# A trunk kernel with a mixture of experts: small loads in three groups, x normalised by ScalarE, and the work around the output projection rearranged

**Profile.** One profiled execution on the slowest core, in us unless ns is written; L12 is line 12 of the kernel. 1 busy time (PEld: TensorE's weight loads), 2 busy tenths in 40 slices (PEclk: granted clock), 3 DMA queues, 4 the chain that ended last, 5 costly groups with the idle time before them and its releaser, 6 DMA issues.

```text
span 1575.1 us, 22197 instructions
## 1 busy us (share of the span) xinstructions
PE 1493.6 (95%) x6777; PEld 1172.9 (74%) x6778; DVE 1395.5 (89%) x1176; ACT 1024.7 (65%) x837; POOL 228.5 (15%) x132
## 2 busy tenths in 40 slices
PE   1899999689999999999999999999999999999997
PEld 1455577568888888888888888888888888888874
DVE  4397787689999999999999999999999999999996
ACT  1112664257777777777777777777777777777763
POOL 1010613000111111111111111111111111111110
PEclk9898979789999999999999999999999999999999
DMA  9962432587999995899999999999999996798973
GB/s 331 416 222 81 146 140 92 191 326 304 383 371 373 378 373 201 336 357 377 377 377 364 373 377 383 384 357 377 381 380 379 367 382 253 295 376 346 377 261 120
DMA packets 80628, 499.46 MB, mean 317 GB/s; under 512 B 11475, under 2 KB 12215, under 8 KB 27261
## 3 DMA queue, kind: packets, MB, share of 16 engines
q1 hardware_dynamic: 48908, 324.85, 50.7%
q10 hardware_dynamic: 19008, 138.42, 21.9%
q0 software_dynamic: 12688, 35.89, 9.4%
HBM read 482.85 MB, written 27.54 MB: 324 GB/s over the span
## 4 chain that ended last, share of the span: by engine, by line
PE 82%; DVE 3%; ACT 1%; issue 0%; DMA 0%; DVEq 0%; ACTq 0%; POOLq 0%
PE ps L1586 31%; PE ps L1612 24%; PE ps L1589 16%; PE ps L1580 2%; PE ps L1569 2%; PE ps L1562 2%; PE ps L1437 2%; DVE arena L1056 0%; PE ps L1660 0%; PE ps L1656 0%; DVE rows L1063 0%; PE ps L1457 0%; PE ps L1652 0%; DVE w_ring L1140 0%; PE ps L1471 0%
## 5 line engine op out<-in xcount | busy, mean ns | idle before, releaser
L717 ACT ACTIVATE w_ring<-w_slots 128x2048 fp32r<-128x2048 f32 x272 | 518.1, 1917 | 229.8 <-PE ps L1589 139.8
L1140 DVE TENSOR_TENSOR w_ring<-w_slots,w_ring 128x2048 fp32r<-128x2048 f32 x272 | 616.8, 2288 | 29.5 <-ACT w_ring L717 25.4
L1586 PE MATMUL ps<-w_ring,xT 128*128 128x512 f32 x2176 | 556.2, 398 | 0.0
L1586 PEld LDWEIGHTS ps<-w_ring,xT 128*128 128x128 f32 x2176 | 406.3, 189 | 85.5 <-issue 0.6
L1612 PE MATMUL ps<-w_ring,aT 128*128 128x512 f32 x1632 | 379.0, 391 | 0.0
L1612 PEld LDWEIGHTS ps<-w_ring,aT 128*128 128x128 f32 x1632 | 303.9, 188 | 61.6
L1146 DVE TENSOR_TENSOR w_ring<-w_slots,w_ring 128x2048 fp32r<-128x2048 f32 x136 | 308.2, 2287 | 24.7 <-ACT w_ring L721 24.7
L1589 PE MATMUL ps<-w_ring,xT 128*128 128x512 f32 x1088 | 292.9, 391 | 0.7 <-DVE w_ring L1140 0.7
L721 ACT ACTIVATE w_ring<-w_slots 128x2048 fp32r<-128x2048 f32 x136 | 257.4, 1925 | 53.7 <-PE ps L1589 53.7
L1589 PEld LDWEIGHTS ps<-w_ring,xT 128*128 128x128 f32 x1088 | 205.2, 189 | 45.1 <-DVE w_ring L1140 1.1
L494 POOL DMA_INDIRECT ys_scratch<-arena,cur_out x33 | 89.7, 2717 | 829.6 <-ACT arena L712 753.7
(11 more groups left out here) (270 smaller groups left out, 1106.0 us busy)
## 6 DMA issues: line engine op xcount, KB each, us to landing
w_slots<-in_exp_w SPq DMA_DIRECT2D x260, 1024.0 KB, 11.6
w_slots<-in_exp_w ACTq DMA_DIRECT2D x132, 1024.0 KB, 6.9
w_slots<-in_w_mod SPq DMA_DIRECT2D x16, 1024.0 KB, 18.7
w_slots<-in_w_in SPq DMA_DIRECT2D x8, 1024.0 KB, 20.8
w_slots<-in_w_mod SPq DMA_DIRECT2D x16, 512.0 KB, 5.2
w_slots<-in_w_out SPq DMA_DIRECT2D x4, 1024.0 KB, 5.0
ys_scratch<-arena POOLq DMA_DIRECT2D x5, 512.0 KB, 7.4
arena<-in_x SPq DMA_DIRECT2D x1, 2048.0 KB, 15.0
```

Of the source, the lines that this page charges most:

```text
L717: nc.scalar.activation(w_ring[:, (k + off) % NRING, HI, :], w1_slots[:, k, :], ACT.Copy).then_inc(h_w1, 1)
L1140: V.tensor_tensor(w_ring[:, r, LO, :], w1_slots[:, k, :], w_ring[:, r, HI, :].bitcast(F32), ALU.subtract).then_inc(d_w1, 1)
L1586: T.matmul(ps[:, n, :], xT[:, x, k, :], w_ring[:, r, HI, 512 * n:512 * n + 512], start=False, stop=False)
```

**Old kernel.**

- time, median of 3: 1575.81 us (1574.79 to 1576.71)
- the profiled execution: 1576.91 us, span 1575.1 us
- PE busy: 1493.6 us, 95%
- DVE busy: 1395.5 us, 89%
- ACT busy: 1024.7 us, 65%
- POOL busy: 228.5 us, 15%
- DMA over the span: 499.46 MB, mean 317 GB/s
- chain of waits: PE 82%, DVE 3%, ACT 1% of the span

**Task.**

```python
cond = jax.nn.silu(c)
mod = cond @ w_mod[l] + b_mod[l]
shift1, scale1, gate1, shift2, scale2, gate2 = jnp.split(mod, 6, axis=-1)
h = _modulate(_rmsnorm(x, norm1_g[l]), shift1, scale1)
proj = h @ w_in[l]
y_conv = conformer_conv(...)      # 31-tap causal depthwise convolution
y_attn = moba_attention(...)      # 4 heads, T5 relative bias
y_pool = multiscale_pool(...)
y_sgu = spatial_gating(...)
mixed = _rmsnorm(concatenate([y_conv, y_attn, y_pool, y_sgu]) per group, mix_out_g[l])
x = x + gate1[:, None, :] * (mixed @ w_out[l])
h = _modulate(_rmsnorm(x, norm2_g[l]), shift2, scale2)
x = x + gate2[:, None, :] * moe_ffn(h, router_w[l], router_b[l], exp_w1[l], exp_b1[l], exp_w2[l], exp_b2[l])
return _rmsnorm(x, final_norm_g)
```

**Change tried.** Six parameter rows are loaded through ScalarE's queue, the relative bias, its buckets and sgu_w through GpSimd's, and three small loads stay ahead of the weights in SyncE's; each group has its own semaphore, and the turns of the parameters wait for their own group. GpSimd's row loads come later, and its skewed stores of the bias wait for all of colsT. ScalarE scales x by the reciprocal root. In the output projection the bias subtractions move from GpSimd to VectorE and the casts to other places of ScalarE's order; VectorE waits for the shift row one operation later; h2 is turned, evacuated and used by the router in halves; the last tile of h2 is stored by GpSimd. The block experts are computed one per partition and spread by one matmul, in place of a compare of 8 blocks and, inside the first expert block, of 20 and the rest.

```diff
 # SyncE: of the small loads only cst, conv_w and sgu_b stay
-            for r, name in ((R_C, "c"), (R_N1, "norm1_g"), (R_N2, "norm2_g"), (R_MIX, "mix_out_g"), (R_CB, "conv_b")):
-                n = a[name].shape[1] // P
-                sp.dma_start(parms[r:r + n, :], a[name].rearrange("l (r q) -> (l r) q", q=P)).then_inc(l_par, 16)
-            sp.dma_start(parms[R_BMOD:R_BMOD + 48, :], a["b_mod"].rearrange("l (r q) -> (l r) q", q=P)).then_inc(l_par, 16)
...
-            sp.dma_start(relb[0:NBUCK, :], a["rel_bias"]).then_inc(l_par, 16)
-            sp.dma_start(relb[NBUCK:NBUCK + 1, :], consts_d[0:1, C_ONES:C_ONES + NH]).then_inc(l_par, 16)
-            sp.dma_start(buckets, buckets_d).then_inc(l_par, 16)
-            sp.dma_start(sguw_r, a["sgu_w"].rearrange("l h i j -> i (l h) j")).then_inc(l_par, 16)
...
-                sp.wait_ge(s["v_h2"], t + 1)
-                sp.dma_start(h2_d[part(t), :], rows[:, t, :]).then_inc(st_h2, 16)
+                if t < NT - 1:
+                    sp.wait_ge(s["v_h2"], t + 1)
+                    sp.dma_start(h2_d[part(t), :], rows[:, t, :]).then_inc(st_h2, 16)
+                sp.wait_ge(s["v_x1"], t + 1)
                 sp.dma_start(x1_d[part(t), :], x1[:, t, :]).then_inc(st_x1, 16)
 # GpSimd
-            for i, name in enumerate(("conv_norm_g", "conv_norm_b", "pool_scale", "sgu_norm_g", "sgu_norm_b")):
-                pool.dma_start(lrows[:, i, :], a[name].to_broadcast([P, GW])).then_inc(l_row, 16)
...
+            pool.dma_start(relb[0:NBUCK, :], a["rel_bias"]).then_inc(l_rel, 16)
+            pool.dma_start(relb[NBUCK:NBUCK + 1, :], consts_d[0:1, C_ONES:C_ONES + NH]).then_inc(l_rel, 16)
+            pool.dma_start(buckets, buckets_d).then_inc(l_rel, 16)
+            pool.dma_start(sguw_r, a["sgu_w"].rearrange("l h i j -> i (l h) j")).then_inc(l_sguw, 16)
...
-            pool.wait_ge(s["v_xn"], NT)
+            pool.wait_ge(s["a_xn"], NT)
+            pool.wait_ge(s["a_hT"], KC)
...
-            pool.wait_ge(s["g_bf"], 1)
-            nc.gpsimd.tensor_tensor(b_f32[0:96, :], b_f32[0:96, :], b_bf, ALU.subtract).then_inc(s["g_bf"], 1)
-            pool.wait_ge(s["g_bf"], 4)
-            nc.gpsimd.tensor_tensor(b_f32[64:96, :], b_f32[64:96, :], b_bf[64:96, :], ALU.subtract).then_inc(s["g_bf"], 1)
...
 # ScalarE
+            for r, name in ((R_C, "c"), (R_N1, "norm1_g"), (R_N2, "norm2_g"), (R_MIX, "mix_out_g"), (R_CB, "conv_b")):
+                n = a[name].shape[1] // P
+                act.dma_start(parms[r:r + n, :], a[name].rearrange("l (r q) -> (l r) q", q=P)).then_inc(l_vec, 16)
+            act.dma_start(parms[R_BMOD:R_BMOD + 48, :], a["b_mod"].rearrange("l (r q) -> (l r) q", q=P)).then_inc(l_vec, 16)
...
+            act.wait_ge(s["v_rs"], 1)
+            for t in range(NT):
+                nc.scalar.activation(rows[:, t, :], x_sb[:, t, :], ACT.Copy, scale=st[:, 8 + t:9 + t]).then_inc(s["a_xn"], 1)
...
+                if t == 0:
+                    act.wait_ge(l_be, 96)
+                    act.wait_ge(s["m_mod"], 2)
+                    nc.scalar.activation(b_f32[0:96, DFF:2 * DFF], b_f32[0:96, DFF:2 * DFF], ACT.Identity,
+                                         bias=cst[0:96, C_ONES:C_ONES + 1]).then_inc(b_one, 1)
+                    act.wait_ge(b_one, 1)
+                    nc.scalar.activation(b_bf, b_f32[0:96, :], ACT.Copy).then_inc(s["g_bf"], 1)
+                if t == 2:
+                    act.wait_ge(s["g_bf"], 2)
+                    nc.scalar.activation(b_bf[64:96, :], b_f32[64:96, :], ACT.Copy).then_inc(s["g_bf"], 1)
                 if 1 <= t < NT - 1:
                     h2T_evac(t - 1)
+                if t == 2:
+                    nc.scalar.activation(b_bf[32:64, :], b_f32[32:64, :], ACT.Copy).then_inc(s["g_bf"], 1)
...
 # VectorE
-                    link(V.reciprocal(st[:, 8:12], st[:, 4:8]))
-                    for t in range(NT):
-                        V.tensor_scalar(rows[:, t, :], x_sb[:, t, :], st[:, 8 + t:9 + t], None, ALU.mult).then_inc(s["v_xn"], 1)
+                    V.reciprocal(st[:, 8:12], st[:, 4:8]).then_inc(s["v_rs"], 1)
...
                     route(0)
+                    dve.wait_ge(s["g_bf"], 4)
+                    V.tensor_tensor(b_f32[64:96, :], b_f32[64:96, :], b_bf[64:96, :], ALU.subtract).then_inc(s["g_bf"], 1)
                 if t + 1 < NT:
                     mixT_evac(t + 1)
+                if t == 2:
+                    dve.wait_ge(s["g_bf"], 1)
+                    V.tensor_tensor(b_f32[0:96, :], b_f32[0:96, :], b_bf, ALU.subtract).then_inc(s["g_bf"], 1)
...
                 if t == 0:
-                    dve.wait_ge(s["a_rows2"], 2)
+                    dve.wait_ge(s["a_rows2"], 1)
                 h2 = rows[:, t, :]
                 link(V.scalar_tensor_tensor(h2, x1[:, t, :], st[:, 132 + t:133 + t], gs2_row, ALU.mult, ALU.mult))
+                if t == 0:
+                    dve.wait_ge(s["a_rows2"], 2)
                 V.tensor_tensor(h2, h2, sh2_row, ALU.add).then_inc(s["v_h2"], 1)
...
-            block_experts(0, FIRST_BLKS)
+            link(V.tensor_scalar(cmp_be, bend, cst[:, C_P:C_P + 1], None, ALU.is_le))
+            link(V.tensor_reduce(st[:, 149:150], cmp_be, AX.X, ALU.add))
+            V.tensor_scalar(st[:, 150:151], st[:, 149:150], float(NE - 1), None, ALU.min).then_inc(s["v_own"], 1)
...
+            dve.wait_ge(s["m_own"], 1)
+            V.tensor_copy(egi[:], ps[:, 4, 0:MAXBLK])
+            link(V.tensor_copy(egf[:], ps[:, 4, 0:MAXBLK]))
...
-                    if k == 5 and not tail:
-                        link(block_experts(FIRST_BLKS, FIRST_BLKS + 20))
-                        block_experts(FIRST_BLKS + 20, MAXBLK).then_inc(s["v_blocks"], 1)
 # TensorE
+            pe.wait_ge(s["v_own"], 1)
+            T.matmul(ps[:, 4, 0:MAXBLK], st[:, 150:151].to_broadcast([P, P]), ident[:, 0:MAXBLK],
+                     start=True, stop=True).then_inc(s["m_own"], 1)
```

More of the change, by code:

```diff
@@ L51 @@
 C_IOB = 641
-C_IOE = C_IOB + MAXBLK
+C_IOE = C_IOB
 C_TOK = C_IOE + NE
 C_DUM = C_TOK + NT
-C_RW = C_DUM + 1
+C_P = C_DUM + 1
+C_RW = C_P + 1
 C_RC = C_RW + 2
@@ L59 @@
 C_N = C_THR + S // P
-FIRST_BLKS = 8
 R_C, R_N1, R_N2, R_MIX, R_BMOD, R_CB, R_N = 0, 8, 16, 24, 32, 80, 82
@@ L74, in constants @@
     c[:, C_PM] = p % NE
-    c[:, C_IOB:C_IOB + MAXBLK] = np.arange(MAXBLK)
     c[:, C_IOE:C_IOE + NE] = np.arange(NE)
@@ L79, in constants @@
     c[:, C_DUM] = S + p
+    c[:, C_P] = p
     for ch in range(2):
@@ L227, in build @@
         cur_tok = sb("cur_tok", [P, 1], U32)
-        cmp_be = view(48, 20 * NE).rearrange("p (b e) -> p b e", b=20)
+        cmp_be = view(48, NE)
         ps = ctx.enter_context(nc.psum_tensor("ps", [P, 8, 512], F32))
@@ L244, in col @@
             return pc[:, r:r + 1]
-        l_cst, l_par, l_x, l_row = (sem("l_" + n) for n in ("cst", "par", "x", "row"))
+        l_cst, l_vec, l_par, l_rel, l_sguw, l_x, l_row = (sem("l_" + n) for n in ("cst", "vec", "par", "rel", "sguw", "x", "row"))
         l_w1 = [sem(f"l_w1_{k}") for k in range(KC)]
@@ L252, in build @@
         l_fin = [sem(f"l_fin_{t}") for t in range(NT)]
-        st_bias, st_h2, st_out = (sem("st_" + n) for n in ("bias", "h2", "out"))
-        names = """e_act e_glu m_modA t_par c_par c_cond a_ss v_var a_sd v_xn t_bias c_bias v_mod0 m_mod0 c_mod t_hT a_hT
+        st_bias, st_h2, st_h2last, st_out = (sem("st_" + n) for n in ("bias", "h2", "h2last", "out"))
+        names = """e_act e_glu m_modA t_par c_par c_cond a_ss v_var a_sd a_xn v_rs t_bias c_bias v_mod0 m_mod0 c_mod t_hT a_hT
                    p_proj v_modB m_mod c_mod12 t_wmix c_wmix g_pw v_conv t_conv
@@ L258, in build @@
                    v_cx a_silu v_mixed t_mixT v_mixT m_out v_x1 v_h2 t_h2T a_h2T m_lg v_gexp a_gexp v_memb m_cnt m_rank
-                   v_tables v_blocks v_gates c_tri v_lg g_first g_bf v_chain t_rows2 a_rows2 a_woH v_woL""".split()
+                   v_tables v_gates v_own m_own c_tri v_lg g_first g_bf v_chain t_rows2 a_rows2 a_woH v_woL""".split()
         s = {n: sem(n) for n in names}
@@ L279, in build @@
         out_r = out_d.rearrange("b (t p) d -> (b t) p d", p=P)
-        N_PAR = 12
+        N_VEC, N_PAR, N_REL = 6, 2, 3
         def part(t):
@@ L395, in _ @@
         def _(pool):
-            for i, name in enumerate(("conv_norm_g", "conv_norm_b", "pool_scale", "sgu_norm_g", "sgu_norm_b")):
-                pool.dma_start(lrows[:, i, :], a[name].to_broadcast([P, GW])).then_inc(l_row, 16)
-            pool.dma_start(rb_sb[:], a["router_b"].to_broadcast([P, NE])).then_inc(l_row, 16)
-            pool.dma_start(rw_sb[:], a["router_w"].rearrange("l (k p) e -> p (l k) e", p=P)).then_inc(l_row, 16)
+            pool.dma_start(relb[0:NBUCK, :], a["rel_bias"]).then_inc(l_rel, 16)
+            pool.dma_start(relb[NBUCK:NBUCK + 1, :], consts_d[0:1, C_ONES:C_ONES + NH]).then_inc(l_rel, 16)
+            pool.dma_start(buckets, buckets_d).then_inc(l_rel, 16)
```

(69 more changed lines are left out.)

**Estimate beforehand.** TensorE was taken as the limit from about 350 us on, unchanged, so earlier savings move the end one for one; before, the weight stream limits the opening. 8 + 4 + 3.5 = 15.5 us gives 1560.3 us, range 1552 to 1569.

**Effect.** Faster: a run takes 0.8% less time than it did.

The changed kernel takes 1564.16 us (median of 4, 1560.36 to 1564.37) against 1575.3 us for the kernel before (median of 4, 1573.73 to 1576.71). The ratio is 0.992 with a 95% interval of 0.9908 to 0.9933, that is 12.6 us less by the ratio and 11.1 us by the two medians. The profiled execution is the shortest of the four, 1560.36 us, with a span of 1558.3 us.

The account below looks back on a forecast made before the run.

Parts of the forecast that it names:

- the opening: Start of the kernel up to the convolution: earlier weight stream, less VectorE work and later bias traffic, together 8 us.
- the output projection: VectorE's multiply and add freed from GpSimd's subtractions, shift-row wait and h2 halves, less added subtractions and cast: net 4 us.
- the expert table: Matmul form of the block experts removes 4.15 us of VectorE work ahead of a weight residual TensorE awaits: 3.5 us.
- the cause named first: In the opening, the weight stream to w_slots starts about 5.7 us sooner, with three small loads ahead of it.
- The skewed stores and the reload: In the opening, skewed bias traffic waits for the turned x and no longer shares the early stream: 2.3 us.
- one limit: In the opening, the weight stream is the limit once issued; the column sums and the projection follow.
- the second subtraction and the cast behind it: In the output projection, VectorE's second subtraction and ScalarE's cast delay the last tile by about 5 us.
- The strongest way to slower: Late small loads eat the opening's gain while casts and subtractions hold up tiles and last h2: about 1580 us.

**Why the prediction was right, and where its steps were off.**

The forecast was 1560.3 us, 15.5 us less, with a range of 1552 to 1569; measured were 1564.16 us and 12.6 us less by the ratio. The way and the range held. Its sum was 8 us from the opening, 4 from the output projection, 3.5 from the expert table. The traces give 8.4, 5.1 and 1.0, and a loss of 1.6 that it did not have: 8.4 + 5.1 + 1.0 - 1.6 = 12.9 us. Only the expert table's term was far off in size, but the two that came out well did so partly by luck.

**The main cause of the gain is the new order of GpSimd's DMA queue in the opening.** With that order alone in the old kernel (seven row loads behind the pool weights, the skewed bias stores behind the turned x) the kernel went from 1575.83 to 1570.51 us, 5.5 us less by the ratio, and the join, the point behind the convolution where VectorE needs its own result and TensorE's, went from 129.93 to 122.97 us. That is 7.0 of the 8.4 us that the whole change wins there. The rearranged output projection is the second cause.

**Opening, 8 us forecast: the size held by luck, the cause named first did not.** The forecast put 5.7 of the 8 us on SyncE's stream of weights, issued at 1.87 us in place of 7.64 once ten of the thirteen small loads ahead of it (it counted twelve) are in other queues. With all those loads back in SyncE's queue the changed kernel took 1562.25 us, against 1564.16 and 1561.66 in two measurements of the changed kernel as it is, and the convolution started at 79.55 us (79.40 with the change). The stream was then issued 3.5 us later, but the parameters were there 5.6 us sooner (their turn began at 4.81 us in place of 10.37), and the third w_mod chunk was used at 20.76 us in place of 20.27. What the stream lacked in the old kernel was room beside GpSimd's row loads. With them the DMA engines were 97% busy from 8 to 12 us and moved 181 GB/s; without them they were 100% busy and moved 422 GB/s, the weights were issued at 5.37 us and not at 7.64, and the third w_mod chunk was used at 20.71 us and not at 26.90, though SyncE still issued its small loads first. The skewed stores and the reload, which the forecast put at 2.3 us, stand for more: back in their early place, together with the row loads that follow them in the queue, they put the join 6.9 us later (128.44 us). How much of that is each one's own is not shown.

**The forecast had one limit where there are two.** It said that the stream limits the opening and that the rest follows. But the projection on TensorE and the convolution on VectorE ended at 129.1 and 129.9 us in the old kernel. Delaying the skewed stores alone started the convolution 3.6 us earlier and left the time at 1575.26 us against 1576.33 (ratio 0.9993, 0.9983 to 1.0002), since VectorE then waited 3.29 us for TensorE. Moving the row loads alone brought TensorE's chain to 126.45 us and the join, which VectorE now set, to 128.19, with a time of 1573.95 us against 1575.83 (ratio 0.9991, 0.9981 to 1.0). Only both together gain clear of the noise. That ScalarE normalises x is the last piece: with VectorE doing it again, the join was at 122.71 us behind a wait of 3.26 us for TensorE, against 121.57.

**Output projection, 4 us forecast: the main mechanism was right, and two wrong sizes nearly cancelled.** The traces show 5.1 us from the join to the first gather; 3.2 of them lie between tile 0's x1 and the last h2, and 1.2 behind the last h2, where it is now turned and used in halves (the forecast had about 1 for that). The forecast took VectorE's multiply of 3.01 us and add of 6.16 us to be held up by GpSimd's subtractions. With those back in the changed kernel the add for tile 1 was 5.74 us in place of 1.23, and the last h2 came 4.1 us later, so that all of the 3.2 us was gone. The Trainium skill, page "SBUF — State Buffer", section "Who interferes with whom", states that a VectorE instruction with two SBUF inputs contends with a GpSimd instruction that reads SBUF, the shared ports being an exclusive lock, and that one with at most one SBUF input, outside VectorE's 2-port modes, does not. This case agrees on both: the add stood until GpSimd was done, and the multiply with one input in PSUM kept its 1.23 us during GpSimd's 6.46 us. The sizes: the forecast counted 6.7 + 1.5 us of gain on the chain and 5 us of delay for the second subtraction and the cast behind it. At tile 1's x1 the changed kernel was indeed 7.9 us further ahead than at tile 0's, but at tile 2's only 4.6, since there the changed kernel's VectorE starts its multiply just as TensorE's products end (260.90 and 260.77 us): TensorE sets the pace. And the subtraction and the cast cost about 2 us, not 5: the last tile's multiply starts 0.6 us behind TensorE's products, and from its x1 to its h2 it is 5.7 us in place of 4.4.

**Expert table, 3.5 us forecast: this is the term that was mis-sized.** It measured about 1.0 us. VectorE's 4.15 us of compares stood on the chain of waits, but TensorE had the two chunks before it to multiply meanwhile, and waited for only 0.71 us. The forecast saw that "a part" would be hidden and took off 0.65 us where about 3.2 had to go. With the block experts alone in the old kernel the stretch from the first gather to VectorE's reading of block 0's first product was 34.15 us in place of 35.06, at about the same granted clock (0.79 and 0.80). Other profiles agree where the clock does: at 0.83 the stretch took 33.7 to 33.8 us in three kernels with the old table and 32.6 and 32.7 in two with the new one. The time with the block experts alone was 1574.73 us, ratio 0.9992 (0.9982 to 1.0002), which is within the noise.

**The loss of 1.6 us.** The forecast had the change leave the expert loop alone. The last block's second product took 12.45 to 12.57 us in all seven profiles of kernels with the new block experts, and 10.97 to 11.02 in the four without them. In each of the seven the granted clock of its first 3 us was 0.50 to 0.52 of full speed, the lower level of 1.2 GHz, and in each of the four 1.00. TensorE waited 2.75 us just before in a kernel of either kind. One of the seven differs from the old kernel by the block experts alone, so the loss comes with them; by what mechanism is open.

**The rest of the profile's 16.8 us is the execution's.** From the first gather to the end of block 1's first product the two profiles compared here differ by 4.5 us, of which the block experts are 1.0. The other 3.5 us lie in matmuls that ran at one clock level in one execution and at the other in the next: the old code took 66.4 us there in this profile and 63.8, 63.8 and 63.9 in those of three kernels that share it, and the changed kernel 61.9 us here and 64.1 when it was run again. So the profile's 16.8 us overstate what the edit gives.

**The strongest way to slower came in part.** The forecast named small loads that land late in the contended stream and eat the opening's gain. In the changed kernel the turn of the parameters began at 10.37 us, before the old kernel's 14.42, but 5.6 us after the 4.81 us of the run with the loads back in SyncE's queue. Against the early issue of the weights that came out even: the join is at 121.57 us with both and at 121.54 with neither.

**What to carry to other kernels.**

Where two engines' chains meet, list both ends before pricing a change: a gain on the later one is worth no more than their distance, here 0.8 us, and one on the earlier nothing, until the other is shortened too. A DMA stage that is 97% busy can still be at under half its rate (181 against 422 GB/s here); look at the GB/s beside the share, and move packets of small rows out of the stretch in which the weights stream. For an operation taken off the chain, count what the next engine would have done meanwhile: the row that shows the price is that engine's wait, not the operation's length.

**What the runs showed of the hardware.**

- With seven row loads of GpSimd's queue in flight, together 0.8 MB in rows of 1 KB and of 128 bytes, the DMA engines moved 96 and 181 GB/s in two windows of 4 us (4 to 8 and 8 to 12 us) while they were 91% and 97% busy; without them it was 188 GB/s at 62% and 422 at 100%. The weights were issued at 7.64 us in the first case and at 5.37 in the second, so the windows do not hold the same traffic. The Trainium skill, page "DMA: Bandwidth & Descriptors", section "Why small descriptors are slow (HBM only)", names a fixed cost for each packet and puts it at 27% for a descriptor of 256 bytes. The direction agrees; the rate fell by more here, by over half, but the packets' own share of that is not shown.
- Beside those row loads SyncE's own issues took longer: the two loads of the bias table 1.14 and 1.33 us in place of 0.32 and 0.27, so the weights were issued at 7.64 us and not at 5.37, with the same loads ahead of them in its queue.
- The same kernel's stretch from the first gather to block 1's first product took 61.9 and 64.1 us in two executions, at a mean granted clock of 1.00 and 0.94 in the part that follows VectorE's reading of block 0's first product. The Trainium skill, page "TensorE: Matmul & The Clock Gate", Part 1, says that the number of matmuls at the lower clock varies from run to run of one kernel; these two traces agree.
